# Half of each weight slab's low part in c_in moves from VectorE to GpSimd

**Trace summary.** One profiled execution on the slowest core, in us unless ns is written; L12 is line 12 of the kernel. 1 busy time (PEld: TensorE's weight loads), 2 busy tenths in 40 slices (PEclk: granted clock), 3 DMA queues, 4 the chain that ended last, 5 costly groups with the idle time before them and its releaser, 6 DMA issues.

```text
span 2005.2 us, 29242 instructions
## 1 busy us (share of the span) xinstructions
PE 1977.7 (99%) x11034; PEld 1671.6 (83%) x11034; DVE 1354.1 (68%) x2356; ACT 898.5 (45%) x1400; POOL 821.0 (41%) x355
## 2 busy tenths in 40 slices
PE   8999999999999999999999999999999999999998
PEld 5778788888888778777878887777899999999997
DVE  5894644567878867787885544689747878644555
ACT  4787544322122252235222212589855344555444
POOL 1002322344434444444344443500546886454443
PEclk9999999999999999999999999999999999999999
DMA  8222211222222334543544452322323555454554
GB/s 339 81 84 84 84 44 62 84 92 97 88 101 84 105 126 184 192 154 141 207 172 180 179 210 102 148 82 78 135 106 128 188 188 187 171 188 156 185 187 146
DMA packets 38699, 278.32 MB, mean 139 GB/s; under 512 B 4416, under 2 KB 4416, under 8 KB 5312
## 3 DMA queue, kind: packets, MB, share of 16 engines
q1 hardware_dynamic: 38592, 276.87, 37.6%
HBM read 275.80 MB, written 1.05 MB: 138 GB/s over the span
## 4 chain that ended last, share of the span: by engine, by line
PE 91%; DVE 3%; ACT 2%; POOL 1%; issue 1%; DMA 1%; SPq 0%; DVEq 0%; POOLq 0%; ACTq 0%
PE PS L513 90%; POOL WL L468 1%; PE PS L786 1%; DMA RAW<-in_stream 1%; ACT WH L878 1%; DVE PS L1325 0%; DMA CD<-in_lruw 0%; DVE CD L1325 0%; ACT PS L878 0%; DVE PS L1328 0%; DVE LT L1328 0%; PE PS L611 0%; ACT TMP L878 0%; ACT HH L878 0%; DVE HL L1328 0%
## 5 line engine op out<-in xcount | busy, mean ns | idle before, releaser
L468 POOL TENSOR_TENSOR WL<-RAW,WH 128x1024 fp32r<-128x1024 f32 x336 | 809.8, 2429 | 1159.6 <-ACT WH L878 1159.4
L513 PE MATMUL PS<-HH,WH 128*128 128x512 f32 (+1 forms) x2272 | 797.6, 351 | 6.7 <-DVE CD L1325 1.8
L513 PE MATMUL PS<-HH,WL 128*128 128x512 f32 (+1 forms) x2272 | 778.2, 343 | 0.0
L513 PE MATMUL PS<-HL,WH 128*128 128x512 f32 (+1 forms) x2272 | 776.0, 343 | 0.4 <-DVE HL L1328 0.3
L878 ACT ACTIVATE WH<-RAW 128x1024 fp32r<-128x1024 f32 x416 | 417.8, 1052 | 664.8 <-PE PS L513 629.7
L513 PEld LDWEIGHTS PS<-HH,WH 128*128 128x128 f32 x2272 | 429.5, 189 | 72.0 <-issue 10.2
L513 PEld LDWEIGHTS PS<-HL,WH 128*128 128x128 f32 x2272 | 428.4, 189 | 60.2 <-issue 6.1
L513 PEld LDWEIGHTS PS<-HH,WL 128*128 128x128 f32 x2272 | 429.1, 189 | 55.5
L513 PE MATMUL PS<-ZH,WH 128*128 128x512 f32 (+1 forms) x992 | 336.6, 339 | 3.7 <-POOL WL L468 3.3
L513 PE MATMUL PS<-ZH,WL 128*128 128x512 f32 (+1 forms) x992 | 335.6, 338 | 0.0
L513 PE MATMUL PS<-ZL,WH 128*128 128x512 f32 (+1 forms) x992 | 335.6, 338 | 0.0
(11 more groups left out here) (180 smaller groups left out, 1642.4 us busy)
## 6 DMA issues: line engine op xcount, KB each, us to landing
RAW<-in_stream SPq DMA_DIRECT2D x208, 1024.0 KB, 4.8
G<-in_modw SPq DMA_DIRECT2D x22, 1024.0 KB, 7.0
CD<-in_modw SPq DMA_DIRECT2D x22, 1024.0 KB, 7.0
CD<-in_lruw SPq DMA_DIRECT2D x2, 2048.0 KB, 9.1
X<-in_xT SPq DMA_DIRECT2D x2, 1024.0 KB, 7.2
S<-in_modw SPq DMA_DIRECT2D x2, 1024.0 KB, 13.0
RAW<-in_modw SPq DMA_DIRECT2D x1, 1024.0 KB, 15.9
TMP<-in_modw SPq DMA_DIRECT2D x1, 1024.0 KB, 17.8
```

What stands on the lines that cost most here:

```text
L468: nc.gpsimd.tensor_tensor(WL[:, a:b], RAW[:, a:b], WH[:, a:b].bitcast(F32), ALU.subtract)\
L513: return nc.tensor.matmul(out, lhs, rhs, start=start, stop=stop)
```

**Timings so far.**

| what | value |
|---|---|
| time, median of 3 (range) | 2006.08 us (2005.21 to 2007.08) |
| profiled execution: time, span | 2007.02 us, 2005.2 us |
| TensorE busy | 1977.7 us (99%) |
| VectorE busy | 1354.1 us (68%) |
| ScalarE busy | 898.5 us (45%) |
| GpSimd busy | 821.0 us (41%) |
| granted TensorE clock, mean | 0.996 |
| TensorE waits in 1294 to 1402 us (layer 1, c_in) | 0.3 us |
| VectorE busy in 105 to 160 us (layer 0, c_in) | 52.59 of 55 us |

**Task.**

```python
a_b, a_c, a_u, q, k, v, r_g, r_u, d_v, d_g, gl = _split_cols(h @ w_in)
...
u = _dwconv(r_u, conv_c) + conv_c_b
...
rec_c, rec = _rglru_bidir(uc, u, lru_wa, lru_ba, lru_wx, lru_bx, lru_lam)
...
r = sigmoid(u_blocks @ wa + ba);  i = sigmoid(u_blocks @ wx + bx)
a = jnp.exp(-8 * softplus(-lam) * r)
b = jnp.sqrt(-jnp.expm1(2.0 * log_a)) * (i * u)
h = scan(a, b)          # forward and reversed
...
y_c = (jnp.gelu(r_g) * rec) @ w_c_out
```

**Modification.** In `c_in` of both layers VectorE makes only the first half of each slab's low part, and GpSimd the second half. GpSimd's list of runs now holds tuples of halves, and its part of the layer-1 norm (`norm_low`) comes ahead of the c_in run instead of the kv run.

```diff
-            runs = [(0, 1, 0)]
+            runs = [(0, 1, ())]
             for l in range(DEPTH):
                 for name, n in STAGES:
-                    first, halves = pair_base(l, name) + 1, 0 if name == "c_in" else 2 if l == 0 or name in POOL_WHOLE else 1
+                    first, halves = pair_base(l, name) + 1, (1,) if name == "c_in" else (0, 1) if l == 0 or name in POOL_WHOLE else (0,)
...
-                    if l > 0 and first == pair_base(l, "kv") + 1:
+                    if l > 0 and first == pair_base(l, "c_in") + 1:
                         norm_low(l, "n1", 2)
                 with pool.Fori(first, end - (end - 1 in ff_first)) as m:
                     for s in range(2):
-                        for h in range(halves):
+                        for h in halves:
                             low(m, s, h)
...
                 def lows(n):
 
                     s, m = n % 2, b + n // 2
-                    for h in range(2):
-                        dve.wait_ge(hi_done[s], 2 * m + (h + 1))
-                        x = slice(s * SLAB + h * HALF, s * SLAB + (h + 1) * HALF)
-                        tt(WL[:, x], RAW[:, x], WH[:, x].bitcast(F32), SUB).then_inc(lo_done[h][s], 1)
+                    dve.wait_ge(hi_done[s], 2 * m + 1)
+                    x = slice(s * SLAB, s * SLAB + HALF)
+                    tt(WL[:, x], RAW[:, x], WH[:, x].bitcast(F32), SUB).then_inc(lo_done[0][s], 1)
```

**After the run.** About level: a run takes 0.19% more time than it did.

The time goes from 2006.14 us (median of 20 runs) to 2009.59 us (20 runs): ratio 1.0019, 95% interval 1.0013 to 1.0025. The change makes the kernel slower by about 3.5 us. One of the 29 runs of the kernel before that stand beside the experiments was slow, 3247.3 us at a granted clock of 0.556, and the ratios leave it out.

A forecast was written before the change was run, and what follows sets the result against it. TensorE was taken to bound the kernel. In layer 1, 7.2 us of VectorE lateness less 0.6 us slack, about 1 us waits and about 1 us saved left some 4.5 us of TensorE waiting: 2010.5 us, range 2005 to 2015.5.

The forecast's parts named there:

- slower by over 0.2%: Outcome for the whole kernel's time, given a chance of 0.52; the point forecast was 2010.5 us.
- within 0.2%: Outcome for the whole kernel's time, given a chance of 0.43.
- TensorE bounds, so freeing VectorE gains nothing: Whole kernel: TensorE is busy for 1977.7 of 2005.2 us, so taking work from VectorE gains nothing by itself.
- Only layer 1 pays, and through VectorE's own half: c_in, layer 1: VectorE is full, its first half lands 0.6 us ahead of use; TensorE would wait some 4.5 us.
- The price of a turn: c_in, layer 1: GpSimd's 2.4 us subtraction holds VectorE, which saves 1.2 us, so each turn costs 1.2 us more.
- The prediction's own row for it: Profile evidence: the same SBUF-only product took VectorE 0.43 us alone and 2.47 us while GpSimd ran its low parts.
- The sum: c_in, layer 1: 7.2 us less slack, waits and early savings; TensorE would wait some 4.5 us.
- VectorE 7.2 us late: c_in, layer 1, five turns before the slab at 1387.11 us: 5 x 2.4 - 4 x 1.2 = 7.2 us.
- 1 us of waits: c_in, layer 1: waits that VectorE still has, about 1 us, come off the 7.2 us.
- 1 us saved in the first two turns: c_in, layer 1: about 1 us that VectorE saves in the first two turns comes off the 7.2 us.
- 0.6 us of slack: c_in, layer 1: VectorE's first half lands some 0.6 us ahead of its use at 1387.11 us; off the 7.2 us.
- Layer 0, which was said to pay nothing because its slack is larger: c_in, layer 0: a slab takes TensorE 14.67 us and the slack is larger, so nothing was expected there.

**Why the prediction was right, and which sizes were off.**

Forecast was 2010.5 us, from 2005 to 2015.5; measured 2009.59 us, 3.5 us over before. Of the three outcomes that were given chances, "slower by over 0.2%" had the largest, 0.52. The measured 0.19% (interval 0.13 to 0.25%) lies on the border of that outcome, just inside "within 0.2%" (0.43): the direction and the mechanism came true, with a smaller loss than forecast.

**The main cause, shown:** while a GpSimd subtraction runs, VectorE instructions whose operands all lie in SBUF are held off. In layer 1's c_in each 2.4 us subtraction stretches a group of VectorE work by 1.8 to 2.2 us (two scans from 2.34 to 4.54 us), while VectorE saves 1.1 us. Its turn, the time from one low part to the next, grows from 12.73 to 13.42 or 13.63 us in most turns; TensorE, which needs 11.87 us for a slab of weights, comes to wait for the half of the low part that VectorE still makes. With GpSimd's subtraction cut from 1024 to 16 columns the kernel took 2007.01 us beside 2007.36 us for the kernel before; with VectorE's work as before and an extra GpSimd subtraction of the same size it took 2022.39 us. The Trainium skill, "SBUF — State Buffer", section "Who interferes with whom", says that a VectorE instruction with two SBUF inputs contends with a GpSimd instruction that reads SBUF, and one with at most one SBUF input, outside VectorE's two-port modes, doesn't. The trace agrees on both: a product with one operand in PSUM kept its 0.69 us beside GpSimd in layer 0, and the SBUF-only product after it took 1.32 in place of 0.69 us.

**TensorE bounds, so freeing VectorE gains nothing:** held. With VectorE relieved and GpSimd's part cut to 16 columns, VectorE had 4 us of 55 free and the time did not fall (ratio 0.9995, interval 0.9987 to 1.0004).

**Only layer 1 pays, and through VectorE's own half:** held. Take TensorE's passage through c_in as the time from ScalarE's first table load in the stage to TensorE's first matmul of the second slab of the next stage, kv. With the change in layer 1 alone, that of layer 1 grew from 94.51 to 97.76 us, as with the whole change; in layer 0 alone both passages stayed within 0.04 us. TensorE's longest wait, 1.25 us, is for the half that VectorE keeps.

**The price of a turn, put at GpSimd's 2.4 us less VectorE's 1.2 us, so 1.2 us:** too high. Most turns of layer 1 grew by 0.69 to 0.90 us, and only the one with the two stretched scans by 1.31 us; the extra subtraction, with nothing taken off VectorE, made a turn 2.0 us longer. So the hold is about 2.0 us and not the whole 2.4 us. The prediction's own row for it said so: the same product took 2.47 us beside GpSimd and 0.43 us alone, which is 2.04 us. The sum came out at 4.5 us of waiting by TensorE in layer 1, from VectorE 7.2 us late, less 1 us of waits, 1 us saved in the first two turns and 0.6 us of slack. Measured from the table load, nothing was saved in the first two turns (VectorE's half at 1319.23 us comes after 12.30 us, before after 12.29 us). For the slab that the sum ends on, VectorE's half came 4.1 us later, (1389.04 - 1306.93) - (1385.29 - 1307.26), and TensorE started the slab 3.5 us later, (1390.31 - 1306.93) - (1387.11 - 1307.26). By the second kv slab it is 97.76 - 94.51 = 3.25 us. A 0.7 us wait of TensorE for GpSimd's low part, which was not there before, comes after it, and a later matmul start on TensorE is 3.8 us later: (1445.62 - 1306.93) - (1442.16 - 1307.26). The timed 3.5 us agrees with this.

**Layer 0, which was said to pay nothing because its slack is larger:** the outcome held, but the reason was another. The price of 1.2 us a turn did not apply at all: GpSimd's run falls there on an unfinished scan, on VectorE's wait for ScalarE and on a PSUM product, and holds VectorE for 0.63 us only, less than it saves. Nothing in the prediction foresaw where GpSimd's run would fall, so this part came out right by luck; whether the slack alone would have covered a hold of 2.0 us is not shown. Where the extra subtraction ran with nothing taken off VectorE, layer 0 did pay, 4.8 us.

**ScalarE was left out of the sum:** part of TensorE's wait, 0.8 us, is for a result of ScalarE, itself late from waiting 4.4 us for VectorE's gelu input in that stretch, where it did not wait for VectorE before:

```profile
ACT TMP L878 <- DVE G L1328: 4.4, 2, 2.2
```

In the sum this wait was counted as if it all came straight from VectorE.

**What to carry to other kernels.**

Before moving work from VectorE to GpSimd, price the move as a hold: most of GpSimd's duration (here 1.8 to 2.2 us of 2.4), less what VectorE spends in that time waiting or on PSUM operands, against what it saves. A half that costs VectorE 1.1 us and GpSimd 2.4 us loses 0.7 to 0.9 us in most turns where VectorE is full, and can be free, as in layer 0, where GpSimd's run meets VectorE's idle time; when GpSimd starts within the turn decides which. And look first at whether the bounding engine waits for the relieved one at all: here it waited 0.3 us in all of layer 1's c_in, so there was nothing to win.

**What was not expected of the hardware.**

Scans are held off like the products: two took 4.54 us beside GpSimd and 2.34 us without. The hold goes both ways: where a scan was running first, GpSimd's 2.4 us subtraction took 3.28 us.
